# Quarter buffers for w_x, single k tiles for x_rows, and two more ring slots in a decoder layer

**Trace summary.** How to read it: one execution, slowest core, us unless ns; L and a number is a source line. 1 busy time by engine, 2 the same in 40 slices (tenths; PEclk the granted TensorE clock), 3 DMA queues, 4 the chain that set the end, 5 groups by cost and what they waited for, 6 DMA issues and landing times.

```text
span 661.1 us, 6164 instructions; the slowest of 8 cores (656.6 to 661.1 us)
## 1 busy us (share of the span) xinstructions
PE 537.7 (81%) x2636; PEld 265.9 (40%) x2636; DVE 165.7 (25%) x250; ACT 164.8 (25%) x214; POOL 2.6 (0%) x13
## 2 busy tenths in 40 slices
PE   1999999998999999998999976666666666666664
PEld 1786666654776688733333321111111111111111
DVE  3775898536233821002000000000000000000002
ACT  3761889547225733402000000000000000000001
POOL 1000000000000000000000000000000000000000
PEclk9999999999999999997999999999999999899999
DMA  8999855469998999999999999999999999999994
GB/s 250 331 335 344 291 193 187 157 248 318 346 343 283 316 344 343 344 347 315 345 345 345 339 340 334 334 339 348 340 336 341 333 346 346 336 347 328 346 339 156
DMA packets 30331, 208.10 MB, mean 315 GB/s; under 512 B 4560, under 2 KB 4576, under 8 KB 5216
## 3 DMA queue, kind: packets, MB, share of 16 engines
q1 hardware_dynamic: 28976, 207.65, 92.4%
q10 hardware_dynamic: 1328, 0.06, 0.1%
HBM read 207.17 MB, written 0.52 MB: 314 GB/s over the span
## 4 chain that ended last, share of the span: by engine, by line
PE 48%; DMA 43%; ACT 4%; DVE 3%; issue 1%; SPq 0%; DVEq 0%
DMA ring<-w_in_ffn 11%; DMA ring<-w_down 10%; DMA spare<-w_in_ffn 10%; PE z_ps L669 9%; DMA late<-w_down 6%; PE bank L558 5%; PE z_ps L392 5%; PE z_ps L394 5%; PE z_ps L393 5%; DMA late<-w_in_ffn 4%; PE bank L392 3%; PE bank L453 3%; PE bank L394 3%; PE bank L393 3%; PE bank L547 2%; DMA ring<-w_x 2%
## 5 line engine op out<-in xcount | busy, mean ns | idle before, releaser
L669 PE MATMUL z_ps<-ring,own 128*64 128x512 f32 x288 | 69.3, 611 | 26.7 <-DMA ring<-w_in_ffn 26.3
L669 PE MATMUL z_ps<-late,own 128*64 128x512 f32 x264 | 62.4, 601 | 19.6 <-DMA late<-w_in_ffn 19.6
L558 PE MATMUL bank<-ring,h_sb 128*64 128x512 f32 x184 | 43.1, 599 | 15.0 <-DMA ring<-w_down 15.0
L392 PE MATMUL z_ps<-act_hi,wx_hi 128*128 128x512 f32 x96 | 39.9, 416 | 15.1 <-DVE act_lo L953 13.7
L669 PEld LDWEIGHTS z_ps<-ring,own 128*64 128x64 f32 x288 | 18.9, 138 | 72.2 <-DMA ring<-w_in_ffn 39.1
L921 ACT ACTIVATE silu_sb<-z_ps 128x256 f32<-128x256 f32 x6 | 2.3, 383 | 178.6 <-PE z_ps L460 178.6
L669 PEld LDWEIGHTS z_ps<-late,own 128*64 128x64 f32 x264 | 16.9, 136 | 61.2 <-DMA late<-w_in_ffn 35.0
L921 ACT ACTIVATE silu_sb<-bank 128x256 f32<-128x256 f32 x5 | 1.9, 383 | 155.5 <-PE bank L460 155.5
L558 PE MATMUL bank<-late,h_sb 128*64 128x512 f32 x120 | 28.6, 601 | 14.7 <-DMA late<-w_down 13.8
L394 PE MATMUL z_ps<-act_hi,wx_lo 128*128 128x512 f32 x96 | 38.4, 400 | 0.0
L393 PE MATMUL z_ps<-act_lo,wx_hi 128*128 128x512 f32 x96 | 38.3, 399 | 0.0
(11 more groups left out here) (206 smaller groups left out, 750.6 us busy)
## 6 DMA issues: line engine op xcount, KB each, us to landing
ring<-w_in_ffn SPq DMA_DIRECT2D x36, 1024.0 KB, 33.2
late<-w_in_ffn SPq DMA_DIRECT2D x33, 1024.0 KB, 32.7
ring<-w_down SPq DMA_DIRECT2D x23, 1024.0 KB, 33.5
ring<-w_out_rows SPq DMA_DIRECT2D x16, 1024.0 KB, 13.6
late<-w_down SPq DMA_DIRECT2D x15, 1024.0 KB, 33.5
spare<-w_in_ffn SPq DMA_DIRECT2D x12, 1024.0 KB, 32.3
ring<-w_x SPq DMA_DIRECT2D x8, 1024.0 KB, 16.1
ring<-w_q SPq DMA_DIRECT2D x8, 1024.0 KB, 17.1
```

Of the source, the lines that this page charges most:

```text
L392: pe.matmul(ps, lh, rh, start=start, stop=False, skip_group_check=shared)
L558: mm = pe.matmul(banks[c // 2][hp * OWN:(hp + 1) * OWN, :], lhs, chunk(kind, n)[:, c * NC:(c + 1) * NC], start=first, stop=last)
L669: mm = pe.matmul(ps[hp * OWN:(hp + 1) * OWN, :], own[:, kt, :], chunk("gu", 8 * i + n)[:, at:at + NC], start=kt == 0, stop=kt == KT - 1)
```

**Timings so far.**

| | before |
|---|---|
| median time of 3 runs | 663.57 us |
| the profiled execution | 662.78 us, span 661.1 us on its slowest core |
| spans of the eight cores | 656.6 to 661.1 us |
| PE busy | 537.7 us (81%) |
| DVE busy | 165.7 us (25%) |
| ACT busy | 164.8 us (25%) |
| moved by DMA | 208.10 MB, mean 315 GB/s |
| chain of waits, by engine | PE 48%, DMA 43%, ACT 4%, DVE 3% |

**Computes.**

```python
def reference(x, ...):
    hn = rmsnorm(x, pre_mix_norm)
    q, k, v, x_lru, g_lru = split(hn @ w_in)            # w_in: 2048 x 5120
    y_attn = stick_breaking_attention(q, k, v)          # 8 heads of 128, strictly causal
    xc = causal_depthwise_conv(x_lru, conv_w, conv_b)   # 4 taps
    h = rg_lru(xc, ...)                                 # gates, h_t = a_t h_(t-1) + sqrt(1 - a_t^2) i_t x_t
    y_lru = h * gelu(g_lru)
    y = concatenate([rmsnorm(y_attn), rmsnorm(y_lru)])
    x = x + rmsnorm(y @ w_out, post_mix_norm)
    hn = rmsnorm(x, pre_ffn_norm)
    f = (silu(hn @ w_gate) * (hn @ w_up)) @ w_down      # D_FF 5632
    return x + rmsnorm(f, post_ffn_norm)
```

**Patch.** The w_x split buffers hold four quarters (512 columns each) in place of two whole chunks, and each quarter is split, awaited and released by itself; the order of the splits is written out by hand among the head work of ScalarE and VectorE. The ring has 13 slots and the two spare slots are gone. The x_rows chunks are split by single k tiles into four buffers over k tiles 12 to 15 of act_hi and act_lo, so late slots 2 and 6 are released by the scores and not by U. The `due` times of the plan are altered. The parameters are loaded into a tensor of their own that has the width of the source, and the three computed coefficients have another.

```diff
-RING = 11
+RING = 13
...
-    use("gates", [0], 138, 1)
+    use("gates", [0], 143.5, 1)
...
-    use("k", range(4), 150, 2)
+    use("k", range(4), 148, 1.8)
     Z_START, U_START = 160, 223
-    use("k", range(4, 6), Z_START + 9, 2)
-    use("k", range(6, 8), Z_START + 22, 2)
+    use("k", range(4, 6), Z_START + 5.5, 2)
+    use("k", range(6, 8), Z_START + 19, 2)
...
-    use("xn", [0], U_START, 1)
-    use("xn", [1], U_START + 3, 1)
+    use("xn", [0], U_START + 2, 1)
+    use("xn", [1], U_START + 12, 1)
     for n in range(8):
-        use("v", [n], U_START + 5 + 6.3 * n, 6.3)
+        use("v", [n], U_START + 1 + 6.35 * n, 6.3)
         if n in (1, 3):
-            use("xn", [2 + n // 2], U_START + 12 + 6.3 * n, 1)
-    use("out", range(8), U_START + 55, 1.75)
+            use("xn", [2 + n // 2], U_START + 17.5 + 6.4 * n, 1)
+    use("out", range(8), U_START + 52, 1.75)
...
-        prm = sb("prm", [P, HEADS, PARAMS + 3])
+        prm = sb("prm", [P, HEADS, PARAMS])
+        coef = sb("coef", [P, HEADS, 3])
...
-            wx_hi = sb("wx_hi", [P, 2, CHUNK], F32R, mix)
-            wx_lo = sb("wx_lo", [P, 2, CHUNK], F32R, mix)
+            wx_hi = sb("wx_hi", [P, 4, CHUNK // 4], F32R, mix)
+            wx_lo = sb("wx_lo", [P, 4, CHUNK // 4], F32R, mix)
         late = sb("late", [P, 8, CHUNK])
-        spare = sb("spare", [P, 2, CHUNK])
...
-        xn_hi, xn_lo = (t[:, 8:16, :].rearrange("p (u b) n -> p u b n", u=2) for t in (act_hi, act_lo))
+        xn_buffers = [t[:, 12:16, :].rearrange("p (u h) (b n) -> p u h b n", h=2, b=TB)[:, u, :, :, :]
+                      for t in (act_hi, act_lo) for u in range(2)]
+        xn_hi, xn_lo = ([t[:, part, :, :] for t in xn_buffers] for part in range(2))
...
-            first_free[RING + n] = (z_step if u < 2 else u_made, 4 * (u + 1))
-            free_at.append(Z_START + 14 + 13 * u if u < 2 else U_START + 42 + 12 * (u - 2))
+            first_free[RING + n] = (z_step, 4 * (u + 1)) if u < 3 else (u_made, 14 if n == 3 else 16)
+            free_at.append(Z_START + (12.5, 26, 35)[u] if u < 3 else U_START + (43 if n == 3 else 49.5))
         for n in range(2):
-            first_free[RING + 8 + n] = (x_done, HEADS)
-            free_at.append(132)
-        for n in range(2):
-            first_free[RING + 10 + n] = (wide_turned, 4 * (n + 3))
-            free_at.append(Z_START + 32 + 11 * n)
+            first_free[RING + 8 + n] = (wide_turned, 4 * (n + 3))
+            free_at.append(Z_START + 31 + 9.5 * n)
...
-                freed[key] = {"wx": (wx_split, n + 1), "xT": (sum_sq_made, 4 * (n + 1)), "xn": (xn_split, n + 3),
+                freed[key] = {"wx": (wx_split, 6 if n == 0 else 4 * n + 4), "xT": (sum_sq_made, 4 * (n + 1)), "xn": (xn_split, 4 * n + 4),
...
+        SPLIT_ORDER = [0, 1, 4, 5, 2, 3, 6, 7] + list(range(8, 4 * HEADS))
+        USE_ORDER = [0, 4, 1, 5, 2, 3, 6, 7] + list(range(8, 4 * HEADS))
+        wx_place = {h: m for m, h in enumerate(SPLIT_ORDER[:4])}
+        for m, h in enumerate(SPLIT_ORDER[4:]):
+            wx_place[h] = wx_place[USE_ORDER[m]]
...
-                    cols = slice(kt * P, (kt + 1) * P)
-                    mm = products(bank[n % 4], (wx_hi[:, n % 2, cols], wx_lo[:, n % 2, cols]),
+                    h, cols = 4 * n + kt // 4, slice(kt % 4 * P, (kt % 4 + 1) * P)
+                    if kt % 4 == 0:
+                        pe.wait_ge(wx_split, SPLIT_ORDER.index(h) + 1)
+                    mm = products(bank[n % 4], (wx_hi[:, wx_place[h], cols], wx_lo[:, wx_place[h], cols]),
                                   (act_hi[:, kt, :], act_lo[:, kt, :]), kt == 0, kt == KT - 1)
-                if kts[-1] == KT - 1:
-                    mm.then_inc(x_done, 1)
+                    if kt % 4 == 3:
+                        mm.then_inc(x_quarter, 1)
...
-                if kt % 4 == 0 or kt < 3:
-                    pe.wait_ge(xn_split, kt + 1 if kt < 3 else kt // 4 + 3)
+                pe.wait_ge(xn_split, kt + 1)
...
-            def wx_part(n):
-                await_chunk(act, "wx", n)
-                if n >= 2:
-                    act.wait_ge(x_done, n - 1)
-                copy_high(wx_hi[:, n % 2, :], chunk("wx", n), wx_high)
+            def wx_part(h):
+
+                await_chunk(act, "wx", h // 4)
+                m = SPLIT_ORDER.index(h)
+                if m >= 4:
+                    act.wait_ge(x_quarter, m - 3)
+                copy_high(wx_hi[:, wx_place[h], :], wx_quarter(h), wx_high)
...
-            act.dma_start(prm[:, :, 0:PARAMS], lru_params).then_inc(small_loaded, 16)
+            act.dma_start(prm[:, :, :], lru_params).then_inc(small_loaded, 16)
...
-                if kt in (3, 7):
-                    xn_part(2 + kt // 4)
+                if kt + 4 < KT:
+                    xn_part(kt + 4)
...
-            for n in range(HEADS):
-                if n + 4 < HEADS - 1:
-                    wx_rest(n + 4)
-                if n + 1 < HEADS:
-                    conv(n + 1)
-                if n < HEADS - 2:
-                    recur(n)
...
+            conv(1)
+            for h in (16, 17, 18):
+                wx_rest(h)
+            recur_in(0)
+            wx_rest(19)
+            recur_on(0)
+            conv(2)
+            recur(1)
+            conv(3)
+            for h in (20, 21, 22):
+                wx_rest(h)
...
```

More of the change, by code:

```diff
@@ L230, in decoder_layer @@
         coef_ready = sem("coef_ready")
-        x_done = sem("x_done")
+        x_quarter = sem("x_quarter")
         x_out = sem("x_out")
@@ L301, in decoder_layer @@
         slots = [ring[:, n, :] for n in range(RING)] + [late[:, n, :] for n in range(8)]
-        slots += [spare[:, n, :] for n in range(2)]
         slots += [wide[:, n, :, :].rearrange("p h n -> p (h n)") for n in range(2)]
@@ L342, in until_used, with wx_quarter, xn_chunk @@
             engine.wait_ge(*freed[key])
+        def wx_quarter(h):
+            return chunk("wx", h // 4)[:, h % 4 * (CHUNK // 4):(h % 4 + 1) * (CHUNK // 4)]
+        def xn_chunk(kt):
+            return chunk("xn", kt // 4).rearrange("p (b n) -> p b n", b=TB)[:, :, kt % 4 * P:(kt % 4 + 1) * P]
+        SPLIT_ORDER = [0, 1, 4, 5, 2, 3, 6, 7] + list(range(8, 4 * HEADS))
[3 more added lines that the diff above has]
+            wx_place[h] = wx_place[USE_ORDER[m]]
         def unit_bank(unit):
@@ L400, in x_tile @@
                         pe.wait_ge(xT_split, kt + 1)
-                    cols = slice(kt * P, (kt + 1) * P)
-                    mm = products(bank[n % 4], (wx_hi[:, n % 2, cols], wx_lo[:, n % 2, cols]),
+                    h, cols = 4 * n + kt // 4, slice(kt % 4 * P, (kt % 4 + 1) * P)
+                    if kt % 4 == 0:
+                        pe.wait_ge(wx_split, SPLIT_ORDER.index(h) + 1)
+                    mm = products(bank[n % 4], (wx_hi[:, wx_place[h], cols], wx_lo[:, wx_place[h], cols]),
                                   (act_hi[:, kt, :], act_lo[:, kt, :]), kt == 0, kt == KT - 1)
-                if kts[-1] == KT - 1:
-                    mm.then_inc(x_done, 1)
+                    if kt % 4 == 3:
+                        mm.then_inc(x_quarter, 1)
             def later_tile(n, halfway=None):
-                pe.wait_ge(wx_split, n + 1)
                 if n >= 4:
@@ L523, in weighted @@
             def weighted(kt):
-                if kt % 4 == 0 or kt < 3:
-                    pe.wait_ge(xn_split, kt + 1 if kt < 3 else kt // 4 + 3)
+                pe.wait_ge(xn_split, kt + 1)
                 if kt >= 2:
                     pe.wait_ge(u_out, kt - 1)
-                u, cols = kt // 4 % 2, slice(kt % 4 * P, (kt % 4 + 1) * P)
+                u = kt % 4
                 for b in range(TB):
@@ L533, in weighted @@
                     part = slice(AT[b], AT[b] + ROWS[b])
-                    mm = products(bank[3 + kt % 2][:, SEQ - ROWS[b]:SEQ], (xn_hi[:, u, b, cols], xn_lo[:, u, b, cols]),
+                    mm = products(bank[3 + kt % 2][:, SEQ - ROWS[b]:SEQ], (xn_hi[u][:, b, :], xn_lo[u][:, b, :]),
                                   (soft_hi[:, part], soft_lo[:, part]), b == 0, b == TB - 1, True)
@@ L581, in _ @@
             for q, n in ((0, 0), (0, 1), (1, 0), (1, 1), (2, 0), (3, 0), (2, 1), (3, 1)):
-                if q == 0:
-                    pe.wait_ge(wx_split, n + 1)
                 x_tile(n, range(4 * q, 4 * q + 4))
@@ L756, in decay @@
                 t, func = ((t_t, ACT.Tanh), (a_t, ACT.Exp), (v_t, ACT.Exp))[which]
-                col = PARAMS + which
                 act.wait_ge(ri_ready, 2 * n + 2)
-                nc.scalar.activation(t[:, n % 2, :], r_t[:, n % 2, :], func, scale=prm[:, n, col:col + 1])\
+                nc.scalar.activation(t[:, n % 2, :], r_t[:, n % 2, :], func, scale=coef[:, n, which:which + 1])\
                     .then_inc(decay_ready, 1)
@@ L772, in _ @@
             wx_part(1)
-            for q in range(1, TB):
-                xT_part(q)
+            wx_part(4)
+            wx_part(5)
+            xT_part(1)
+            wx_part(2)
```

(133 more changed lines are left out.)

**Outcome.** The kernel now needs 0.72% less time.

The changed kernel takes 659.16 us (median of four runs), the kernel before 663.8 us in the same session; the ratio of the comparable runs is 0.9928 with a 95% interval of 0.9909 to 0.9948. One of the four runs, 696.73 us with two cores at a granted clock of 0.86, counts in the median but not in the ratio. The profiled execution took 658.53 us with a span of 656.8 us on its slowest core (before: 662.78 and 661.1 us).

A forecast was written before the change was run, and what follows sets the result against it. TensorE was taken to bound the kernel until about 305 us, then DMA, with the end set by what is loaded by then; 4 us for slots plus 1 us for the start less 0.5 us gave 663.6 - 4.5 = 659.1 us, range 655.8 to 663.3.

The forecast's parts named there:

- the slots: Two ring slots added from the start, the two spare ones given up: 4 us faster.
- TensorE's earlier start: Second x tile starts without the 1.40 us wait for the whole w_x split, moving later releases: 1 us faster.
- smaller instructions: Smaller instructions of DVE and ACT: 0.5 us taken off the gain.
- the larger term: The 4 us expected from two ring slots usable from the start.
- What bounds the kernel: TensorE until about 305 us, then DMA to 650 us; the end is set by how much is loaded at 305 us.
- The early ring slots carry the lead: Two more ring slots put the queue 2 MB, some 6 us, ahead by 138 us; most of it stays.
- what keeps the lead: At 200 to 225 us, late slots 2 and 6 come free after 12 score steps, so most of the lead stays.
- A lead is not starved after 225 us: Issues between 225 and 300 us have about 9 us of queue ahead, so a 5 to 6 us lead survives.
- the rival: Late w_x quarters stall TensorE about 1 us at six later tiles; lead 3 us, about 666.5 us; slower 0.12.
- The parameter load: Loading the parameters moves few bytes; nothing was counted for it.

**Why the prediction was right and where a step of it failed.**

The runs named here are from two later sessions on two chips, where TensorE's granted clock was lower up to about 240 us (0.84 to 0.96 in most stretches, against 1.00 in the traces of the result) and the kernel before takes 678.3 and 678.0 us. Every ratio is to the kernel before on the same chip.

The forecast was 659.1 us, 4.5 us less than 663.6, with 4 us for the slots and 1 us for TensorE's earlier start, less 0.5 us for smaller instructions. Measured were 659.16 us against 663.8. The total fits, but the step that named the source of the larger term failed where it was tested, so that the close fit is in part luck. One thing stays open: at the lower clock the whole change is worth 2.3 us (0.9966 of before), half of what it is worth in the result, and the parts were told apart only there.

**What bounds the kernel: held.** The DMA share is 1.00 from 305 us to the end in both kernels, and 1.43 MB more loaded from 305 us on are 4.2 us at 0.341 MB/us. The Trainium skill ("Perfetto Trace Analysis", Optimization Strategy) says that a kernel can have several regimes whose most-contended engine differs. The trace agrees (core 7 after): PE is busy 90.0 of 90 us in 60 to 150 us at a DMA share of 0.59 to 0.84, and 143 of 210 us in 430 to 640 us at 1.00.

**The early ring slots carry the lead: failed.** The step was that the queue is 2 MB ahead at 138 us, and that most of this lead stays because late slots 2 and 6 come free in the scores. It was 2.05 MB ahead at 138 us, but 1.21 MB at 150 us, once the kernel before had filled its two spare slots, and 1.18 MB at 200 us. With the two slots held back until all x tiles (the eight products of w_x with the whole input) were done, the kernel took 0.9959 of before (0.9942 to 0.9976), beside 0.9966 (0.9947 to 0.9985) for the change as it is. So on that chip filling idle DMA time between 60 and 150 us was worth nothing that could be measured: of 2.04 MB that the early slots had brought at 138 us 0.58 were left at 200 and 0.07 at 245 us. The Trainium skill (the same section) says of a gap that repeats on the engine that should be saturated that it "can mean there isn't enough SBUF/PSUM for the next tile to be allocated". The trace agrees: in the kernel before, core 4, the queue waits for releases for 85.8 of the 90 us. But the two slots that filled part of it gave no time on that chip, as the queue ran dry again later.

**The main cause, as far as the runs show it, is the two late slots that the scores release, by way of x_rows (the input rows that the attention sums up) split by single k tiles.** The step took them for what keeps the lead; at the lower clock they are what makes it. With this part undone and all the rest of the change left in, the kernel took 0.9999 of before (0.9981 to 1.0016); with this part alone it took 0.9966 (0.9946 to 0.9987), the whole gain on that chip, where the change took 0.9966. Without it the DMA share in 210 to 230 us is 0.73, with it 1.00 (core 0). In the traces of the result the same place is 206 to 214 us: its DMA share is 0.69 to 0.78 on the eight cores before and 0.98 to 1.01 after, and the lead rises from 1.18 MB at 200 us to 2.27 MB at 225 us. The 1.18 MB that are there already at 200 us are not of this part; how much of them reaches the end at full clock (1.00) was not tested.

**A lead is not starved after 225 us: failed in part.** The step took the median of 12.4 us from issue to landing as a cushion. But this queue issues its loads in order, so one that waits holds all behind it. With a shorter backlog it came to the load of x_own (the core's own rows of the input, into a buffer that the attention has used) at 215 us (core 7) in place of 224 (core 4 before), waited 9.9 us in place of 3.3, and ran down to a share of 0.84 in 226 to 232 us. Of 2.27 MB at 225 us 1.44 were left at 305 us. With that load moved behind the first FFN chunk the gap closed and the kernel took 0.9968 of before, no faster than the change itself (0.9966, on the other chip), since the next slots are held by U, the attended rows: 0.90 in 260 to 300 us.

**TensorE's earlier start: right in kind, its size not settled.** 1 us was taken for it, from a wait of 1.40 us on core 4, the slowest core before. There the products for the core's own rows of q start at 50.35 us in place of 51.72, and x_own is issued at 225.70 in place of 227.11, 1.4 us earlier each. Over the eight cores the median moves by 0.9 us (50.3 to 49.4). The traces before and after split the cores in two halves:

| cores | first product of q's own rows, before / after | MB at 305 us, before / after |
|---|---|---|
| 1, 2, 5, 6 | 49.1 to 49.5 / 49.0 to 49.5 us | 91.3 / 92.5 (mean) |
| 0, 3, 4, 7 | 51.1 to 51.7 / 47.8 to 50.4 us | 90.5 / 92.3 (mean) |

Cores that did not start earlier gained 1.2 MB or 3.5 us all the same; the others gained 1.8 MB or 5.2 us. By this the start is worth about 1.7 us on the cores that have it, among them the slowest of before, and the early and late slots together 3.5 us. This split is an estimate from two traces, and part of it is chance: the very first product, which waits for the split of the input, comes at 14.2 to 14.4 us on cores 3 and 7 before and at 12.2 and 13.0 us after, while on cores 2 and 6 it goes the other way, from 12.6 and 12.8 to 13.8 us. Which cores start late differs from trace to trace. That TensorE's time counts at all was shown by a wait added ahead of its second x tile: with TensorE 4.1 us later at the FFN the kernel took 1.0013 of before, against 0.9968 on the same chip for a kernel without the wait, which has the load of x_own moved besides. On the chips with the lower clock the start gave nothing that could be seen (0.9999 with everything but the x_rows part); the own rows of q start only 0.5 us earlier there (medians 53.6 with quarters, 54.1 without). At full clock no part was run by itself, so the shares of the x_rows part, of the early slots and of the start in the 4.6 us stay open.

**The cost of smaller instructions: none to be seen.** 0.5 us was taken off for it. VectorE is busy 168.9 in place of 165.7 us, but the waits of PE between 60 and 305 us are as before to 0.3 us, the longest 2.8 us in both and none of them on a w_x quarter. For the same reason the rival, a stall of 1 us at each of six later x tiles, did not come: PE is busy 29.99, 30.00 and 30.00 us in the three windows of 30 us from 60 to 150 us.

**The parameter load: as counted.** 896 fewer packets under 512 bytes (4560 to 3664), and nothing of it in the time.

**What to carry to other kernels.**

In a prefetch through a fixed ring that ends in a DMA-bound stage, add up the bytes moved and look for the late places where the queue runs dry. At the lower clock two slots free at the end of the scores gave 2.2 us, of the 6.2 us that their 2.1 MB take at 340 GB/s, as the next dry places took the rest; two slots free earlier gave nothing that could be measured, however idle the DMA engines look in the earlier stretch. In-order queues have other waits than slots; a load that waits for a buffer's last reader (here x_own, 9.9 us) holds all behind it, and when one dry place is closed the next one should be sized before the gain is counted. A static plan of slots with guessed due times can cost several microseconds by one wrong guess: the due times of eight chunks, 3 us too early, cost about 0.8% (1.0084 of before with them, 0.9999 without, on two chips), as one chunk got a slot that came free late and its load held all behind it.

**What was not expected of the hardware.**

TensorE's granted clock in the FFN differs from run to run and did not matter here. In the profiled execution of the change it was 0.83 in 305 to 340 and 0.81 in 340 to 430 us on core 7, between the levels of 1.2 and 2.4 GHz (0.5 and 1.0), and a group of 32 FFN products took 8.40 to 8.56 us. Before it was near 1.00 on core 4 and the same groups took 6.87 to 7.02 us. PE caught up with the DMA stream at 430 us in place of 374, with no effect on the end. From the chain of waits of the kernel after:

```profile
325.75 8.56 PE z_ps L677 x32
334.31 8.40 PE bank L568 x32
...
423.59 7.00 PE z_ps L677 x27
430.59 32.60 DMA ring<-w_in_ffn
```

On the two chips of the experiments the granted clock was 0.85 to 0.86 on core 0 as early as 35 to 60 us, with PE busy all the time, and every release came later: x_own was issued 15.5 us later, and all kernels took about 15 us more. The Trainium skill ("TensorE: Matmul & The Clock Gate", Seeing it yourself) tells of a peak-current limiter that takes a whole die to 13/16 (0.81) of the clock once three of its cores run dense products. The value agrees, 0.81 in 340 to 430 us. The conditions do not, and the measurement decides: in the same trace all eight cores ran products without a pause from 35 to 150 us at 1.00, and cores 4 and 5 had a mean of 0.985 and 0.989 while cores 6 and 7 of the same die had 0.944.

Why half of the cores began the own rows of q late before the change can be read in part from the first products. On core 1 they started at 12.64 us, were 0.43 us apart until 15.76 us and 0.23 us apart after; on core 4 they started at 13.73 us and were 0.43 us apart until the wait at 19.2 us. The granted clock reads 1.00 for that stretch (12 to 20 us on core 4), so the slower pace shows in the distances alone. What made the first product of core 4 1.1 us later is not shown.
